# Experts in blocks of 128 rows, fed by tables, with all expert weights cast in DRAM first

**Profiler page.** The page is one execution under the profiler, slowest core; times in us unless marked ns, Lnnn a source line. Parts: engine busy times, 40 slices in busy tenths (PEclk is TensorE's granted clock), DMA queues, the critical chain, the costliest instruction groups (busy, mean ns, idle before and its releaser), DMA issues.

```text
span 1800.9 us, 26404 instructions; the slowest of 8 cores (1773.9 to 1800.9 us)
## 1 busy us (share of the span) xinstructions
PE 1018.8 (57%) x9168; PEld 696.1 (39%) x9168; DVE 650.2 (36%) x1384; ACT 537.5 (30%) x1012; POOL 253.0 (14%) x407
## 2 busy tenths in 40 slices
PE   0718586484873847838655436646646656656500
PEld 0506354262551634616433324434534434434300
DVE  0506365373564644646444201101111111111265
ACT  0514545254352543534523101101111111111222
POOL 4111111312103021030120100000000000000142
PEclk9958687695875968859676668878878878878855
DMA  9980252543535335234361599899889889889354
GB/s 179 246 256 2 47 94 49 116 73 94 95 48 117 72 94 87 57 94 107 67 142 62 127 216 221 178 238 196 195 242 187 193 225 201 193 223 180 103 171 158
DMA packets 61856, 254.10 MB, mean 141 GB/s; under 512 B 7392, under 2 KB 24416, under 8 KB 47456
## 3 DMA queue, kind: packets, MB, share of 16 engines
q0 software_dynamic: 18800, 126.91, 40.3%
q1 hardware_dynamic: 42928, 125.51, 20.4%
HBM read 303.26 MB, written 90.70 MB: 219 GB/s over the span
## 4 chain that ended last, share of the span: by engine, by line
PE 32%; DMA 23%; DVE 14%; issue 11%; ACT 11%; SPq 6%; POOL 1%; DVEq 1%; ACTq 0%; POOLq 0%
DMA xb<-Xs_scr 10%; DMA Ys_scr<-Yo 10%; PE psum L663 7%; PE psum L880 6%; SPq L397 6%; PE psum L863 4%; PE psum L816 3%; PE psum L870 3%; DVE hT L1199 2%; PE psum L853 2%; DMA Xs_scr<-h2b,d2i 2%; DVE x L1424 1%; DVE x L1421 1%; DVE St L1297 1%; ACT fjunk L1147 1%
## 5 line engine op out<-in xcount | busy, mean ns | idle before, releaser
L663 PE MATMUL psum<-hT,win 128*128 128x256 bf16 x1792 | 250.6, 302 | 1.9 <-issue 1.9
L663 PEld LDWEIGHTS psum<-hT,win 128*128 128x128 bf16 x1792 | 184.9, 108 | 42.0 <-issue 2.7
L853 PE MATMUL psum<-ident_b,xb 128*128 128x128 bf16 x512 | 45.9, 261 | 231.0 <-DMA xb<-Xs_scr 125.5
L880 PE MATMUL psum<-wd,hmid 128*128 128x512 bf16 x512 | 128.4, 408 | 32.7 <-DVE hmid L1406 27.1
L863 PE MATMUL psum<-xbT,wg 128*128 128x256 bf16 x1024 | 129.3, 289 | 18.8 <-DVE xbT L1402 18.8
L853 PEld LDWEIGHTS psum<-ident_b,xb 128*128 128x128 bf16 x512 | 40.8, 119 | 238.7 <-issue 236.9
L1406 DVE TENSOR_TENSOR hmid<-sil,psum 128x1024 bf16<-128x1024 f32 x32 | 39.1, 1222 | 235.5 <-PE psum L870 235.5
L863 PEld LDWEIGHTS psum<-xbT,wg 128*128 128x128 bf16 x1024 | 104.9, 103 | 42.9 <-issue 21.6
L1413 DVE CAST Yo<-psum 128x512 bf16<-128x512 f32 x64 | 43.6, 691 | 209.5 <-DMA Ys_scr<-Yo 131.5
L1180 DVE SCALAR_TENSOR_TENSOR acc<-raw,dcw_s,acc 128x256 f32<-128x256 f32 x288 | 118.0, 481 | 2.8 <-ACT acc L992 2.4
L870 PE MATMUL psum<-xbT,wu 128*128 128x256 bf16 x1024 | 117.0, 273 | 0.0
(11 more groups left out here) (266 smaller groups left out, 1764.1 us busy)
## 6 DMA issues: line engine op xcount, KB each, us to landing
wg<-w_gate POOLq DMA_DIRECT2D x22, 1024.0 KB, 15.0
wu<-w_up POOLq DMA_DIRECT2D x22, 1024.0 KB, 21.9
wd<-w_down POOLq DMA_DIRECT2D x22, 1024.0 KB, 28.4
Xs_scr<-zt SPq DMA_DIRECT2D x32, 512.0 KB, 7.8
xb<-Xs_scr SPq DMA_DIRECT2D x32, 512.0 KB, 18.9
Ys_scr<-Yo SPq DMA_DIRECT2D x32, 512.0 KB, 10.6
Wb_scr<-w_gate POOLq DMA_DIRECT2D x10, 1024.0 KB, 10.7
Wb_scr<-w_up POOLq DMA_DIRECT2D x10, 1024.0 KB, 10.9
```

The lines of the kernel that those rows point to most:

```text
L663: mm = e.matmul(ps(bk, TB, TB * j), lhsT=win[:, i0 + j, kc, :], rhs=hT[:, kc, :], start=(kc == 0), stop=(kc == 7))
L853: mm = e.transpose(tb[:, kc * RP:(kc + 1) * RP], xb[:, par, r, kc * 128:(kc + 1) * 128], ident_b[0:RP, 0:RP])
L880: mm = e.matmul(ps(4 + v % 4, 512, 0, 0, RP), lhsT=hmid[:, par, fc, r * RP:(r + 1) * RP], rhs=wgt[s][2][:, fc, dh * 512:(dh + 1) * 512], s ...
```

**Timings so far.**

| what | value |
|---|---|
| median of 3 runs | 1806.62 us (1804.63 to 1816.94) |
| profiled execution, its time | 1802.53 us |
| profiled execution, span of its slowest core | 1800.9 us |
| TensorE busy | 1018.8 us (57%) |
| VectorE busy | 650.2 us (36%) |
| ScalarE busy | 537.5 us (30%) |
| chain that ended last: TensorE / DMA / VectorE / ScalarE | 32% / 23% / 14% / 11% |
| DMA bytes of the core | 254.10 MB |
| HBM read / written | 303.26 / 90.70 MB |

**Task.**

```python
x = x + concat([short_conv_mixer(...), gated_deltanet(...)]) @ w_out
h = rms_norm(x, ffn_norm_g)                  # N = 2048 tokens per core, D = 1024
x = x + hier_moe(h, ...)
return rms_norm(x, final_norm_g)

# hier_moe: 4 groups of 8 experts; each token picks one group and 2 experts in it
...
padded = (counts + 127) // 128 * 128         # every expert's tokens in blocks of 128
block_expert = minimum(searchsorted(pad_end, arange(n_blocks) * 128, side='right'), 31)
xb = h_pad[slot_tok].reshape(n_blocks, 128, D)
def expert_block(xblk, e):                   # w_gate, w_up: 1024 x 512, w_down: 512 x 1024
    return (silu(xblk @ w_gate[e]) * (xblk @ w_up[e])) @ w_down[e]
out = zeros(N + 1, D).at[slot_tok].add(yb * slot_gate)
```

**Modification.**

`Xs` and its zero fills go. The normalized rows are stored in token order in `H2`, and the router scatters only token numbers into a table `Tv` (32 x 2048). Every expert has one fixed block of 128 rows; 31 further blocks take whatever rows go beyond 128, and small tables, computed once after the dense stage, say which expert and which rows each of them has. Rows and, for the 31 blocks, weights are gathered by these tables. A further block that no expert needs takes the last expert's index and loads its weights like any other. All 96 weight matrices are cast into DRAM from GpSimd's queue, one every 5 steps of the dense plan, and every block loads bf16 weights. In the products the rows are now the stationary operand and the weights move (512 columns); the product of silu and up is transposed on TensorE before the down product. The combine has three gather buffers, and every other tile's last product goes to ScalarE and GpSimd.

```diff
-CAP = 256
+NOV = 31
+NBLK = NE + NOV
...
-        for n in range(NE):
-            e.dma_start(out=Xs[n * CAP:(n + 1) * CAP, :].rearrange("(p a) (b c) -> p (a b) c", a=2, c=512), in_=zsrc).then_inc(d_z, 16)
-        e.dma_start(out=Xs[DUMP:DUMP + 128, :]...).then_inc(d_z, 16)
-        e.dma_start(out=Ys[DUMP:DUMP + 128, :]...).then_inc(d_z, 16)
+        e.dma_start(out=Tv.rearrange("(p a c) o -> p a (c o)", a=2, c=256), in_=zt[:].bitcast(I32)[:, None, :].to_broadcast([128, 2, 256])).then_inc(d_z, 16)
...
+    def static_weights(e, m):
+        s = m % NSLOT
+        e.wait_ge(d_pre[m], 48)
+        e.dma_start(out=wslot[s][:, 0:4096], in_=Wb[m * 128:(m + 1) * 128, 0 * 4096:1 * 4096]).then_inc(h_wg[s], 16)
+        ...
+    def cast_weights(e, k):
+        src = (w_gate, w_up, w_down)[k % 3]
+        e.dma_start(out=Wb[k // 3 * 128:(k // 3 + 1) * 128, k % 3 * 4096:(k % 3 + 1) * 4096].rearrange("p (a c) -> p a c", a=2), in_=src[k // 3]).then_inc(d_pre[k // 3], 16)
...
-            if b >= 1 and nfill % 14 == 0 and npre < 3 * NPRE:
...
+            if nstep > CAST_FROM and (nstep - CAST_FROM) % CAST_EVERY == 0 and ncast < 3 * NE:
+                cast_weights(e, ncast)
+                ncast += 1
...
-                        e.indirect_dma_start(out=Xs, out_offset=bass.IndirectOffsetOnAxis(ap=di[:, tt:tt + 1], axis=0), in_=h2b[:, t, :], in_offset=None, ...).then_inc(d_sc[2 * t + w], 16)
+                        e.indirect_dma_start(out=Tv, out_offset=bass.IndirectOffsetOnAxis(ap=dv[:, w, tt:tt + 1], axis=0), in_=tokid[:, tt:tt + 1], in_offset=None).then_inc(d_sc[2 * t + w], 16)
...
+        def rows_in(i):
+            e.wait_ge(s_Td, Td.at(0, "IS" if i < NE else "IO"))
+            if i >= NXB:
+                e.wait_ge(s_T, i - NXB + 1)
+            e.indirect_dma_start(out=xb[:, i % NXB, :], out_offset=None, in_=H2, in_offset=bass.IndirectOffsetOnAxis(ap=tidx[:, i:i + 1], axis=0)).then_inc(d_xb[i % NXB], 16)
+        def weights_in(i):
+            s, k = i % NSLOT, i - NE
+            e.wait_ge(s_Y, 2 * (i - NSLOT) + 2)
+            e.wait_ge(s_Td, Td.at(0, "W0"))
+            e.indirect_dma_start(out=wslot[s][:], out_offset=None, in_=Wb, in_offset=bass.IndirectOffsetOnAxis(ap=widx[:, k:k + 1], axis=0)).then_inc(d_wx[s], 16)
...
+        for m in range(NE):
+            e.wait_ge(d_pre[m], 48)
+        for i in range(3, NBLK):
+            rows_in(i)
+            if i - 2 >= NE:
+                weights_in(i - 2)
...
+        for i in range(NBLK):
+            if i + 1 < NBLK:
+                gate(i + 1)      # 8 products of 128 x 512
+            hturn(i)             # 4 transposes
+            if i + 1 < NBLK:
+                up(i + 1)        # 8 products
+            if i + 2 < NBLK:
+                turn(i + 2)      # 8 transposes
+            down(i)              # 8 products
...
+            if t >= 3 and t % 2 == 0:
+                u = t - 3
+                e.wait_ge(s_cs, u // 2 + 1)
+                e.wait_ge(d_g3, 16)
+                e.tensor_tensor(out=x1[:, u, :], in0=x1[:, u, :], in1=g3bc[:], op=ALU.mult).then_inc(s_cp, 1)
```

More of the change, by code:

```diff
@@ L117 @@
 SHARED_BANKS = (0, 1, 2, 7)
[L120 to L150, removed]
+CAST_FROM = 24
+CAST_EVERY = 5
 def build():
@@ L200, in build @@
     d_sc = [sem("d_sc%d" % i) for i in range(4)]
[L201 to L206, removed]
+    d_h2 = [sem("d_h2%d" % i) for i in range(2)]
+    d_pre = [sem("d_pre%d" % i) for i in range(NE)]
+    d_ts, d_to, s_Td, s_Tp = sem("d_ts"), sem("d_to"), sem("s_Td"), sem("s_Tp")
+    d_xb = [sem("d_xb%d" % i) for i in range(NXB)]
+    d_wx = [sem("d_wx%d" % i) for i in range(NSLOT)]
     h_wg = [sem("h_wg%d" % i) for i in range(NSLOT)]
@@ L209, in build @@
     h_wd = [sem("h_wd%d" % i) for i in range(NSLOT)]
[L210 to L211 removed]
+    s_T, s_G, s_U, s_H, s_Y = sem("s_T"), sem("s_G"), sem("s_U"), sem("s_H"), sem("s_Y")
+    s_xbT, s_sil, s_hm, s_hT, s_ya, s_yv = sem("s_xbT"), sem("s_sil"), sem("s_hm"), sem("s_hT"), sem("s_ya"), sem("s_yv")
+    d_ys = [sem("d_ys%d" % i) for i in range(NYO)]
     d_x1l, d_g3 = sem("d_x1l"), sem("d_g3")
[L214 to L216 removed]
+    d_g1 = [sem("d_g1_%d" % i) for i in range(NG)]
+    d_g2 = [sem("d_g2_%d" % i) for i in range(NG)]
+    s_fz, s_cv, s_cva, s_cs, s_cn, s_cp, d_out = sem("s_fz"), sem("s_cv"), sem("s_cva"), sem("s_cs"), sem("s_cn"), sem("s_cp"), sem("d_out")
     SEM = {"Aa": (s_Aa, Aa), "Ad": (s_Ad, Ad), "Ca": (s_Ca, Ca), "Dd": (s_Dd, Dd)}
@@ L241, in build @@
     ident_b = sb(keep, "ident_b", [128, 128], BF16)
-    d1i = sb(keep, "d1i", [128, NT], I32)
-    d2i = sb(keep, "d2i", [128, NT], I32)
+    ident_f = sb(keep, "ident_f", [128, 128], F32)
+    ones_b = sb(keep, "ones_b", [128, 128], BF16)
+    ustr_b = sb(keep, "ustr_b", [128, 128], BF16)
+    cumm = sb(keep, "cumm", [128, 32], BF16)
+    tokid = sb(keep, "tokid", [128, NT], I32)
+    dv = sb(keep, "dv", [128, 2, NT], I32)
+    pcol_i = sb(keep, "pcol_i", [128, 2], I32)
+    pcol = sb(keep, "pcol", [128, 2], F32)
+    icol_i = sb(keep, "icol_i", [128, 32], I32)
+    icol = sb(keep, "icol", [128, 32], F32)
     gt1 = sb(keep, "gt1", [128, NT], F32)
@@ L358, in build @@
     m_p = sb(dense, "m_p", [128, 2, 32], F32)
-    m_vl = sb(dense, "m_vl", [128, 2, 32], F32)
     m_d = sb(dense, "m_d", [128, 2], F32)
-    cumm = sb(dense, "cumm", [128, 32], BF16)
     dense.close()
     ex = ExitStack()
-    wgt = [(sb(ex, "wg%d" % s, [128, 8, FF], BF16), sb(ex, "wu%d" % s, [128, 8, FF], BF16), sb(ex, "wd%d" % s, [128, 4, D], BF16)) for s in range(NSLOT)]
+    wslot = [sb(ex, "w%d" % s, [128, 3 * 4096], BF16) for s in range(NSLOT)]
+    wgt = [(w[:, 0:4096].rearrange("p (k f) -> p k f", f=FF), w[:, 4096:8192].rearrange("p (k f) -> p k f", f=FF), w[:, 8192:12288].rearrange("p (k f) -> p k f", f=D)) for w in wslot]
@@ new lines, in build @@
+    xbT = sb(ex, "xbT", [128, 2, 8, 128], BF16)
+    sil = sb(ex, "sil", [128, FF], F32)
+    hm = sb(ex, "hm", [128, FF], BF16)
+    hmT = sb(ex, "hmT", [128, 4, 128], BF16)
+    Yo = sb(ex, "Yo", [128, NYO, D], BF16)
+    g3bc = sb(ex, "g3bc", [128, D], F32)
+    G1 = sb(ex, "G1", [128, NG, D], BF16)
+    G2 = sb(ex, "G2", [128, NG, D], BF16)
+    fjunk = sb(ex, "fjunk", [128, D], BF16)
+    ts_i = sb(ex, "ts_i", [32, 128], I32)
+    ts_f = sb(ex, "ts_f", [32, 128], F32)
+    to_i = sb(ex, "to_i", [32, 128], I32)
@@ new lines, in build @@
+    to_f = sb(ex, "to_f", [32, 128], F32)
+    tidx = sb(ex, "tidx", [128, 64], I32)
+    cnt = sb(ex, "cnt", [32, 1], F32)
+    cnt_i = sb(ex, "cnt_i", [32, 2], I32)
+    nb_b = sb(ex, "nb_b", [32, 128], BF16)
+    ib = sb(ex, "ib", [128, 2, 32], F32)
+    cp = sb(ex, "cp", [128, 32], F32)
+    nv = sb(ex, "nv", [128, 32], F32)
+    ep = sb(ex, "ep", [128, 4], F32)
+    row_i = sb(ex, "row_i", [128, 1], I32)
+    big = G1[:, 0, :].rearrange("p (a b) -> p a b", b=32)
+    ei = sb(ex, "ei", [128, NOV], F32)
@@ L409, in sp_program @@
                     e.dma_start(out=x1d[(2 * b + t) * 128:(2 * b + t + 1) * 128, :], in_=xt[:, t, :]).then_inc(d_x1s[t], 16)
+            elif st == "D" and n == "T01":
+                for t in range(2):
+                    e.wait_ge(s_Dd, Dd.at(b, "H%d" % t))
+                    e.dma_start(out=H2[(2 * b + t) * 128:(2 * b + t + 1) * 128, :], in_=h2b[:, t, :]).then_inc(d_h2[t], 16)
             elif st == "D" and n == "RK" and b + 1 < NB:
@@ L417, in sp_program @@
                     e.dma_start(out=xt[:, t, :], in_=x_tok[(2 * b + 2 + t) * 128:(2 * b + 3 + t) * 128, :]).then_inc(d_xt[t], 16)
+            if (st, b, n) == ("A", NB - 1, "Z1"):
+                e.wait_ge(s_fill, USE[("A", NB - 1, "Z1")] + 1)
+                for m in range(2):
+                    static_weights(e, m)
         for i in range(4):
@@ L422, in sp_program @@
             e.wait_ge(d_x1s[t], 16 * NB)
[L423 to L449, removed]
@@ new lines, in sp_program @@
+            e.wait_ge(d_h2[t], 16 * NB)
+        e.wait_ge(s_Dd, Dd.at(NB - 1, "I2"))
+        e.wait_ge(s_Dg, 2 * NB)
+        e.dma_start(out=ts_i[:], in_=Tv.rearrange("(e r) o -> e (r o)", r=S)[:, 0:128]).then_inc(d_ts, 16)
+        for m in range(2, NSLOT):
+            static_weights(e, m)
+        for i in range(NBLK):
+            e.wait_ge(s_ya, i + 1)
+            e.wait_ge(s_yv, i + 1)
+            e.dma_start(out=Ys[i * 128:(i + 1) * 128, :], in_=Yo[:, i % NYO, :]).then_inc(d_ys[i % NYO], 16)
+            if i + NSLOT < NE:
+                e.wait_ge(s_Y, 2 * i + 2)
+                static_weights(e, i + NSLOT)
+            if i == 4:
+                e.dma_start(out=g3bc[:], in_=bass.AP(g3_h, 0, [[0, 128], [1, D]])).then_inc(d_g3, 16)
+            if i >= 8 and i % 3 == 0 and (i - 8) // 3 < NT:
+                t = (i - 8) // 3
+                e.dma_start(out=x1[:, t, :], in_=x1d[t * 128:(t + 1) * 128, :]).then_inc(d_x1l, 16)
@@ L571, in pool_program @@
                 for t in range(2):
-                    for w, di in ((0, d1i), (1, d2i)):
+                    for w in range(2):
```

(218 more changed lines are left out.)

238 lines of the change are left out of this document (61 added, 177 removed).

**Predicted.** It took the opening as bound by one queue and the expert stage by transfers; opening -40, combine -35, dense stage +20, tables +15 and expert stage +20 summed to -20 us, forecasting 1787 us, range 1715 to 1865.

**After the run.** Run time went up by 22.0%.

The changed kernel takes 2202.42 us (median of 4 runs, 2195.99 to 2209.21) against 1805.62 us of the kernel before, a ratio of 1.220 (95% interval 1.211 to 1.228). It is 22% slower.

| mark or stretch | before | after | difference |
|---|---|---|---|
| second block's norm begins | 127.5 us | 107.4 us | -20 |
| from there to the first rows asked for by an expert block | 885.5 us | 1210.1 us | +325 |
| expert stage, first rows to first gather of the combine | 685.2 us | 805.3 us | +120 |
| combine, to the end | 102.7 us | 79.7 us | -23 |
| span | 1800.9 us | 2202.5 us | +402 |

The account below looks back on a forecast made before the run.

Parts of the forecast that it names:

- the price of a cast: Dense stage: about 8 us of the transfer engines for each cast, so 96 casts bring them near 90% busy.
- the 20 us charged for the dense stage: Dense stage: 20 us added for the mixers' slower loads and for casts left over at the end.
- counter-case: Dense stage: casts run one after another at 10.9 us, 96 need 1046 us, kernel about 1870 us; chance of slower 0.32.
- The expert stage was expected 20 us longer: Expert stage: 240 MB at 2.9 us per MB, 700 us of transfers, 703 us expected for the stage, 20 more.
- The two small gains: Opening: 40 us saved without the zero fills; combine: 35 us saved by a third buffer and GpSimd's share of last products.
- The tables: In front of the first expert block: computing the tables adds some 15 us.

**Why the prediction was wrong.**

The main cause: 96 weight matrices are cast from DRAM to DRAM in the dense stage in place of 30, and these casts fill the transfer engines from 150 us on, at 11.9 us for each. By this price 96 of them take 1142 us from the first issue at 118 us, to 1260 us; the trace has the last packet of a cast at 1275 us, and the first expert rows came at 1317 us in place of 1013. With only 10 experts cast (the other 22 then compute with these experts' weights), and everything else of the change in place, the ratio to the kernel before fell from 1.242 to 1.074, some 305 us.

The step that failed was the price of a cast, and with it the 20 us charged for the dense stage. The prediction took 8 us from a DMA share of 40% in a dense stage with 30 casts, found that 96 would bring the engines near 90%, and charged 20 us for it. The 8 us were enough where casts are few: away from other work of their queue one took 7.0 us of the engines' time in the kernel before, and 6.7 us in the new one with 10 experts cast. With all 96, the same stretch of the stage showed 9.4 us and 750 us of it 10.4 us, and the other loads of the dense stage had to come out of the same time, so that one cast passed every 11.9 us. A share of 90% worked out from a price at low load was no reserve at all.

The same prediction named the right mechanism as its counter-case, casts one after another at the 10.9 us from issue to landing, 1046 us in all, and gave a slower kernel 0.32. Its 1870 us were still short: with a cast every 11.9 us the landing time of a single one is not an upper bound on its price in a crowd either, and the expert stage lost 100 us more than was charged. Which part of the rise is the engines' and which the memory's, no run here shows. What is seen is that the casts alone move 199 MB in 750 us (66.19 MB written and twice as much read), 265 GB/s, and that copies that read half as much cost 7.6 us. The casts also leave in packets of 8 KB, 128 for each, where those of the kernel before left in 32 of 32 KB; the equal price away from other work, 6.7 and 7.0 us, speaks against that as the reason.

A second thing stands in the traces, which the prediction put at nothing: the scatters of 4-byte token numbers. In the kernel with 10 experts cast, the 22 us from 432 us on, behind such scatters, had the engines busy for 0.93 of the time at 21 GB/s, where the stage away from them moved 84 GB/s at 0.46. Over the whole stage a cast took 8.3 us there on the core read. No run leaves the scatters out, so that they are the cause is not shown; and the 305 us that came back with the scatters in place show that it is the smaller loss.

That GpSimd stood still for 293 us behind its own scatters looks like the cause in the trace and isn't. With that wait taken away the kernel kept its time (ratio 1.235, where the unedited kernel read 1.220 and 1.242): the dense plan ended earlier, and the last scatters still came behind the last casts.

The expert stage was expected 20 us longer and became 120 us longer. Here too the price failed: the bytes were right, 240 MB, but not what a MB costs. The prediction used the mean of 2.9 us per MB of the hardware queue before and hoped for better with longer rows. The blocks with plain loads ran at 322 GB/s (3.1 us per MB), those fed by tables at 278 GB/s (3.6 us per MB), both with the engines full, as windows of 300 and 340 us in the stage show. The Trainium skill, HBM Reference, section "Specifications (TRN2)", gives about 358 GB/s for each core when both cores of a pair stream. An estimate from that page would be 670 us for the 240 MB; the trace stays below that rate, and the stage took 805 us.

Of these bytes, those for blocks that nobody needs are about a fifth, 14 of 63 sets of weights. With 17 further blocks in place of 31, which is enough for every core's tokens, the stage fell from 805 to 626 us. A block that no expert needs costs some 13 us, the price of loading the last expert's weights again.

The two small gains were right in kind and about half to two thirds in size: without the zero fills the second block began 20 us earlier (40 expected), and the combine took 23 us less (35 expected). The opening gave back less because block 0's own work then took the place of the fills: the second block's load no longer waited for stores but for the first block. The tables were charged 15 us, and that was about right: in the run with ten experts cast, where the transfer engines had room, 20 us passed from the issue of the last scatter to the first rows asked for (1022.1 to 1042.5 us), 15 of them until that scatter had landed, where 3 us passed before the change.

The two losses together are the whole: with ten experts cast and 17 further blocks the new structure took 1746 us, 0.961 of the kernel before. That kernel leaves out the own weights of 22 experts; it measures the loss and is not one to use.

**What to carry to other kernels.**

Take the price of a transfer from a stretch in which the engines are as full as they will be after the change; where, as here, the sum comes near 90% of a stage, treat the stage as bound by transfers, add the other loads, and charge the whole difference. A transfer moved ahead of the stage that needs it is free only as far as its bytes fit beside that stage's own: casting ahead in DRAM writes every weight once more and reads it once more. Padding blocks that load like real ones cost like real ones where the stage is bound by loads.

**What the runs showed of the hardware.**

- The same 1 MB cast from DRAM to DRAM took 6.7 us of the 16 engines' time in 81 us with few casts and no scatter, and 9.4 us in the same stretch with a full queue; over 750 us with scatters among them, 8.3 us when 28 passed (8.3 to 10.2 us on the eight cores) and 10.4 us when 63 did. Copies of 1 MB in bf16, at a share of 0.86 to 0.95, took 7.6 us.
- Behind scatters of 4-byte token numbers the engines stood at a share of 0.93 and moved 21 GB/s (432 to 454 us of the run with ten experts cast). In the run with 17 further blocks added to that, they moved 16 GB/s at 0.85 from 300 to 322 us, 4 us after its first such scatters were issued. The kernel before, whose scatters carry rows of 2 KB, moved 97 GB/s at 0.58 from 442 us on, right behind its own.
- A scatter of 128 token numbers of 4 bytes took 18.9 us from issue to landing (median in the run with ten experts cast, where a cast landed within 8.6 to 10.1 us), where scatters of 128 rows of 2 KB took 3.4 to 3.9 us before the change. The cause was not looked into.
- Weight loads by table, one row of 24 KB for each partition, ran at 278 GB/s with the engines full, plain loads of the same bytes in rows of 8 KB at 322 GB/s. Many of the table's loads read the same expert again, but that does not look like the reason: with 17 further blocks, of which the cores need 14 to 17, the table's queue moved 38.58 MB in 82.2% of 170 us, 276 GB/s while busy, and with 31 blocks 83.68 MB in 90.6% of 340 us, 272 GB/s. Whether the table, the longer rows or the issuing queue costs the difference, the runs don't tell.
